# Attention loops: six weight splits moved from GpSimd to VectorE, and exponentials ahead of the probability copy on ScalarE

**Trace summary.** How to read it: one execution, slowest core, us unless ns; L and a number is a source line. 1 busy time by engine, 2 the same in 40 slices (tenths; PEclk the granted TensorE clock), 3 DMA queues, 4 the chain that set the end, 5 groups by cost and what they waited for, 6 DMA issues and landing times.

```text
span 793.8 us, 12695 instructions
## 1 busy us (share of the span) xinstructions
PE 776.1 (98%) x5133; PEld 679.3 (86%) x5133; DVE 513.3 (65%) x753; ACT 405.3 (51%) x649; POOL 232.8 (29%) x186
## 2 busy tenths in 40 slices
PE   7999999999999999999999999998999999999996
PEld 6889988999888889987778888987887888888885
DVE  4756864764547657865557965766678776777453
ACT  5754436534565545344335545717766555556341
POOL 3031895570742000036009910126002111011010
PEclk9999999999999999999999999999999999999999
DMA  8997895387721554654545556430363656655651
GB/s 218 213 266 217 208 207 150 82 193 170 167 81 51 187 173 147 213 171 147 158 136 158 179 195 185 135 132 2 119 220 127 199 186 210 187 176 172 220 177 54
DMA packets 77821, 130.72 MB, mean 165 GB/s; under 512 B 4414, under 2 KB 28210, under 8 KB 77634
## 3 DMA queue, kind: packets, MB, share of 16 engines
q1 hardware_dynamic: 76418, 125.00, 54.4%
q0 software_dynamic: 1200, 4.83, 1.9%
q10 hardware_dynamic: 144, 0.07, 0.0%
HBM read 128.82 MB, written 1.06 MB: 164 GB/s over the span
## 4 chain that ended last, share of the span: by engine, by line
PE 94%; DVE 2%; ACT 2%; issue 1%; DMA 1%; POOL 0%; DVEq 0%; SPq 0%; POOLq 0%; ACTq 0%
PE ps L1508 15%; PE ps L1516 15%; PE ps L1512 15%; PE ps L1548 10%; PE ps L1527 6%; PE ps L1531 6%; PE ps L1535 6%; PE ps L1552 5%; PE ps L1615 2%; PE ps L1634 2%; PE ps L1647 1%; PE ps L1646 1%; PE ps L1645 1%; PE ps L1925 1%; PE ps L1790 1%
## 5 line engine op out<-in xcount | busy, mean ns | idle before, releaser
L914 DVE TENSOR_TENSOR w_lo<-stage,w_hi 128x1024 fp32r<-128x1024 f32 x226 | 296.1, 1329 | 164.8 <-ACT w_hi L627 164.4
L627 ACT ACTIVATE w_hi<-stage 128x1024 fp32r<-128x1024 f32 x232 | 242.5, 1061 | 237.1 <-PE ps L1516 116.8
L1508 PE MATMUL ps<-w_hi,act_t 128*128 128x512 f32 (+1 forms) x376 | 102.5, 396 | 3.1 <-issue 2.6
L1516 PE MATMUL ps<-w_lo,act_t 128*128 128x512 f32 (+1 forms) x376 | 99.6, 388 | 1.0 <-issue 1.0
L1548 PE MATMUL ps<-act_t,w_hi 128*128 128x512 f32 x352 | 88.3, 393 | 0.7 <-DVE act_t L951 0.7
L1508 PEld LDWEIGHTS ps<-w_hi,act_t 128*128 128x128 f32 x376 | 68.4, 189 | 18.5 <-issue 5.7
L1516 PEld LDWEIGHTS ps<-w_lo,act_t 128*128 128x128 f32 x376 | 70.2, 190 | 15.7 <-issue 1.2
L1512 PE MATMUL ps<-w_hi,act_t 128*128 128x512 f32 (+1 forms) x312 | 82.3, 387 | 0.0
L1548 PEld LDWEIGHTS ps<-act_t,w_hi 128*128 128x128 f32 x352 | 63.3, 189 | 12.1 <-issue 0.9
L1512 PEld LDWEIGHTS ps<-w_hi,act_t 128*128 128x128 f32 x312 | 58.0, 189 | 12.0
L1527 PE MATMUL ps<-act_t,w_hi 128*128 128x256 f32 x416 | 58.8, 284 | 0.0
(11 more groups left out here) (364 smaller groups left out, 1195.4 us busy)
## 6 DMA issues: line engine op xcount, KB each, us to landing
stage<-in_even_w_in SPq DMA_DIRECT2D x64, 512.0 KB, 5.7
stage<-in_odd_w_in SPq DMA_DIRECT2D x48, 512.0 KB, 4.2
stage<-in_w_gate_up SPq DMA_DIRECT2D x44, 512.0 KB, 4.6
stage<-in_w_down SPq DMA_DIRECT2D x22, 512.0 KB, 4.5
stage<-in_even_w_out SPq DMA_DIRECT2D x16, 512.0 KB, 4.3
stage<-in_odd_w_out SPq DMA_DIRECT2D x16, 512.0 KB, 4.1
stage<-in_w_in SPq DMA_DIRECT2D x10, 512.0 KB, 3.7
stage<-in_w_out SPq DMA_DIRECT2D x8, 512.0 KB, 4.9
```

The source lines that it names most:

```text
L627: nc.scalar.activation(w_hi[:, u % RING, :], stage[:, u % RING, :], ACT.Copy).then_inc(hi_ready, 1)
L914: nc.vector.tensor_tensor(w_lo[:, u % RING, :], stage[:, u % RING, :], w_hi[:, u % RING, :].bitcast(F32), ALU.subtract).then_inc(lo_ready, 1)
L1508: mm(out[:, b, :], a_hi(k)[:, tok[b]], hi[:, i, :], start=(k == 0), stop=False)
L1516: ins = mm(out[:, b, :], a_hi(k)[:, tok[b]], lo[:, i, :], start=False, stop=(k == k_tiles - 1))
```

**Starting point.**

- time, median of 3 runs (us): 795.62 (794.69 to 798.08)
- profiled execution's own time (us): 795.62
- its span (us): 793.8
- TensorE busy / weight loads busy: 98% / 86%
- VectorE / ScalarE / GpSimd busy: 65% / 51% / 29%
- granted TensorE clock: 0.996

**Reference program.**

```python
z = rms_norm(x, g_norm) @ w_in            # qa ka va ga fa qb kb vb gb
ya = forgetting_attention(hA(qa), hA(ka), hA(va), log_f)
yb = dilated_attention(hB(qb), hB(kb), hB(vb))
y = concat([ya * silu(ga), yb * silu(gb)])
return x + y @ w_out
# within an attention, for each head:
p = softmax(q @ k.T * scale + bias)       # 256 x 256, causal
out = p @ v
```

**Patch.** GpSimd's `split_lo` and its semaphore go. VectorE's `split_lo` takes the six units in turn, one behind the work of heads 4, 8 and 12 of each attention. In ScalarE's attention loop the exponentials of head n are issued ahead of the copy of head n-2. The two waits on `wait_lower`, in SyncE's stream and in TensorE's, become waits on the one semaphore `lo_ready`.

```diff
+SPLIT_HEADS = (4, 8, 12)
...
-        lower_by_pool = [last_unit[v] + 1 + i for v in (("va", 1), ("vb", 1)) for i in range(3)]
...
                     if u >= RING:
-                        wait_lower(sp_eng, u - RING)
+                        sp_eng.wait_ge(lo_ready, u - RING + 1)
...  (GpSimd)
-            split_lo(0)
-            split_lo(1)
             scale_gates(0)
-            split_lo(2)
...
-            split_lo(3)
-            split_lo(4)
             scale_gates(2)
-            split_lo(5)
             scale_gates(3)
...  (ScalarE)
                 for n in range(16 * half + 2, 16 * half + 16):
+                    exponentials(n)
                     if copied_by_act(n - 2):
                         copy_prob_act(n - 2)
-                    exponentials(n)
                     if n == 16 * half + 2:
                         ahead((v, 1))
...  (VectorE, split_lo)
-                    if u in lower_by_pool:
-                        continue
...  (VectorE, the loop over heads, behind score_max, copy_prob, invert and gate_heads)
+                    if i in SPLIT_HEADS:
+                        split_lo(last_unit[v] + 2 + SPLIT_HEADS.index(i))
...  (TensorE)
-                wait_lower(pe, chunks[name][0] + j)
+                pe.wait_ge(lo_ready, chunks[name][0] + j + 1)
```

More of the change, by code:

```diff
@@ L251, in build @@
         landed = [sem(f"unit_landed_{i}") for i in range(RING)]
-        hi_ready, lo_ready, lo_ready_pool, unit_used = sem("hi_ready"), sem("lo_ready"), sem("lo_ready_pool"), sem("unit_used")
+        hi_ready, lo_ready, unit_used = sem("hi_ready"), sem("lo_ready"), sem("unit_used")
         drained = [sem("chunk_drained_even"), sem("chunk_drained_odd")]
@@ L318, in build @@
         SPLIT = (1, 2, 6, 8)
-        lower_by_pool = [last_unit[v] + 1 + i for v in (("va", 1), ("vb", 1)) for i in range(3)]
-        def wait_lower(eng, u):
-            if u in lower_by_pool:
-                eng.wait_ge(lo_ready_pool, lower_by_pool.index(u) + 1)
-            else:
-                eng.wait_ge(lo_ready, sum(i not in lower_by_pool for i in range(u + 1)))
         def copied_by_act(n):
@@ L469, in times_a @@
                 return ins
[L471 to L475, removed]
             def scale_gates(g):
```

**Effect.** The kernel now needs 1.3% more time.

The changed kernel takes 805.32 us (803.68 to 807.30) against 796.85 us (794.69 to 799.47) for the kernel before: some 8.5 us slower. The ratio on record is 1.0126, with a 95% interval of 1.0083 to 1.0169; the two medians alone, of four runs each, stand at 1.0106. All 20 executions on record of the changed kernel lie between 803.58 and 815.53 us, with a median of 806.0, and even the fastest is above the slowest of the kernel before (799.47). The profiled execution took 803.58 us, its span is 801.8 us (793.8 before), at a granted clock of 0.996 as before. TensorE is busy 776.6 us, before 776.1, so its busy time hardly moved while the span grew.

What follows compares the result with a forecast made beforehand. The prediction took TensorE, busy 98% of the span, as the bound. Eight copies, each delaying the product 0.85 us, added 6.8 us to the kernel before, giving 802.4 us, range 799.3 to 805.0.

Steps and rivals of the forecast that it cites:

- the attention loops are TensorE's and almost free of waits: Two attention loops: TensorE hardly waits; its waits for ScalarE's copies, 0.8 us in all, bound any gain.
- the split's move off GpSimd gains nothing: Six w_lo subtractions, 2.37 us each on GpSimd, prepare weights read only after the attention; moving them shortens nothing on the path.
- its cost on VectorE hides behind the stall: At heads 4, 8, 12 splits delay maxima some 1.2 us, within the time TensorE loses waiting for ScalarE's copy.
- the later stretches give nothing back: After the attention loops: the stretches are TensorE's own and return none of the lost time.
- taking all eight alike, 8 x 0.85 = 6.8 us: ScalarE's four copies in each of two loops: each delays TensorE's product 0.85 us, as worked out for head 6.
- The strongest way to the other side: Attention loops: earlier exponentials let TensorE run ahead, removing 0.8 us of waits, 794.8 us; faster by over 0.5%: chance 0.05.

**Why the direction and the mechanism were right and the size was not.**

**The main cause.** The attention loops got longer because of the order on ScalarE, which works its instructions off in the order in which they are issued. The change puts the exponentials of head n+2 ahead of the copy of head n's turned probabilities, and those exponentials need a maximum that VectorE has not made yet. TensorE, which sets the time, then stands and waits for the copy. With this order put into the kernel before, and nothing else changed, the two attention loops took 27.35 and 27.41 us; with the whole change they took 27.36 and 27.43, and before 23.43 and 23.50. TensorE's wait for ScalarE's copies grew from 0.8 to 7.3 us in both. So the 7.86 us that the loops lost are the order's. They are nearly all of the 8.5 us between the measured times; the other 0.6 us are less than what either kernel varies from run to run (794.69 to 799.47 us before, 803.68 to 807.30 after).

**That the attention loops are TensorE's and almost free of waits was right.** There was next to nothing to win there. The prediction put the wait for ScalarE's copies in the two loops at 0.8 us in all; 0.2 us of that stand in a later attention, so the loops had some 0.6 us. There was something to lose on any engine that feeds TensorE just in time. Its busy time shows almost none of the loss: 776.1 us before, 776.6 after. The Trainium skill, "Perfetto Trace Analysis", section Identifying the Most-Contended Engine, calls matmul busy share a poor measure of how near a kernel is to its roofline. No run here tests that; the share went from 98% to 97% as the span grew, and it was the wait for one line that told the cause.

**That the split's move off GpSimd gains nothing, and that its cost on VectorE hides behind the stall, was right.** With the splits moved and ScalarE's old order kept, the loops took 24.83 and 24.90 us, 1.40 us each more than before, 1.2 us of it in waits of TensorE for VectorE's maxima. With both parts of the change the loops are no longer than with the order alone. The splits are hidden only because the other part is worse.

**That the later stretches give nothing back was nearly right.** The stretch between the loops is 72.49 us in both traces. Behind the second loop the profiled execution after is 1.24 us shorter, and ahead of the first it is 1.38 us longer. The traces show where: TensorE begins the forget gate's matmuls at 58.36 us in place of 57.00, after a wait of 1.38 us for their weight split, and the kernel before has an idle stretch of 1.05 us at 523 us, with no releaser in the profile, that the changed kernel lacks. No experiment followed these two; the first varied from none to 3.6 us among the five traces (last section).

**The step that failed was the size of the one cost in the sum: "taking all eight alike, 8 x 0.85 = 6.8 us".** It measured 7.86 us. ScalarE copies heads 0, 2, 6 and 10 of each loop, and 0.85 us is the delay that the prediction worked out for the copy of head 6, the only one that it read from rows. By the start of the product that reads each copy, counted from the loop's start, the first loop lost 0.98 us at head 0, 0.78 at head 2, 0.87 at head 6, 1.19 at head 10 and 0.11 behind it: 3.93 us, or 0.98 for each copy where 0.85 was taken. Head 6 came out as forecast, 0.87. But the stall at head 6 also cost something behind it, which the sum left out: from the product of head 6 to the next scores TensorE took 0.71 us before (140.92 to 141.63) and 0.82 after (144.93 to 145.75). These 0.11 us are counted in head 10's 1.19, and head 10's own are the 0.11 behind it. At head 0 the copy had no slack: TensorE waited 0.25 us for it already before. Why head 2 cost less, no run shows. Head 10 was the largest miss, and its rows stood in the trace of the kernel before (start us, us, engine, instruction):

```profile
144.64 1.22 DVE L1118 TENSOR_TENSOR gate_a<-ps,gate_a 128x1024 f32<-128x1024 f32 x1
...
146.00 0.49 ACT L737 ACTIVATE prob_t<-ps 128x384 f32<-128x384 f32 x1 [0.73 <-PE ps L1634]
...
146.11 0.29 DVE L1101 CUSTOM_DVE_ANT_0 prob<-ps,big 128x128 f32<-128x128 f32 x1
...
146.76 0.33 PE L1645 MATMUL ps<-v,prob_t 128*128 128x64 f32 x2
```

VectorE gates eight heads (144.64) ahead of the maximum of head 12. That maximum is there at 146.40, when the copy of head 10 has already begun, at 146.00. Before, the copy did not depend on it; now it does, and the arithmetic of head 6 (the exponentials 0.90 us, the copy 0.47, the step to the product 0.04) gives 146.40 + 0.90 + 0.47 + 0.04 = 147.81 in place of 146.76, 1.05 us and not 0.85. With the 0.11 us from behind head 6 that is 1.16 of the measured 1.19. With the gating put off to behind head 15 TensorE's wait for this copy fell from 0.93 to 0.69 us, the same as at head 6.

**The rest of the miss is the base.** The forecast of 802.4 us stood on 795.62 us, the median of three runs; the kernel before measured 796.85 us over four. 6.8 us above that is 803.65 us. So the 2.9 us by which the measured 805.32 us exceed the forecast are 1.2 from the base, 1.1 from the loops and 0.6 of spread; they lie 0.3 us above the range's upper end of 805.0. The base is no matter of the mechanism: three runs were too few to fix it to a microsecond.

**The strongest way to the other side, a time of 794.8 us, did not happen.** The earlier exponentials did not let TensorE run ahead, since it needs the copy of head n sooner than the exponentials of head n+2. Those of head 8 were there in time before: they ended by 141.44 us, and TensorE began to turn head 8 at 142.49.

**What to carry to other kernels.**

On an engine that works in order, swapping two instructions gives the second one all the waits of the first. Ask what the instruction now in front waits for, and how much slack the one behind it had; here, at head 6, it was 0.26 us against an extra 0.9 us of exponentials and the wait for a maximum. Work out such a term for every place where it occurs, not once times the count, since what else stands in the feeding engine's order differs from place to place. And a part of a change that seems free beside another may only be hidden by it: test each part alone.

**What the runs showed of the hardware that was not expected.**

Early in the kernel, long before the loops, TensorE waits for a small weight split of the forget gate (`wf_lo`), which VectorE makes behind the splits of the streamed weights. In the five profiled executions this wait was none in the kernel before, 1.4 us with the whole change, 0.2 with the order alone, 3.6 with the moved splits alone and 3.2 with the first gating put off. The two without a lasting wait are the two in which GpSimd keeps its splits, but those begin nearly 70 us later, and one execution each doesn't tell a cause from chance; no run tested it.

The two longest of these waits were followed by a lower clock. With the gating put off, TensorE stood idle for 3.15 us, and from 58 to 64 us the granted clock is 0.50, the lower of its two levels (1.2 GHz), and 1.00 again from 66 us. With the moved splits alone it is 0.50 from 60 to 64 us, behind an idle stretch of 3.62 us. The forget gate's 24 matmuls took 5.49 us in both, against 3.11 us in the kernel before. In the other three traces the clock there is 1.00, also behind the wait of 1.38 us. These two executions began their first loop 3.97 and 4.74 us later than the kernel before.

That is as large as the differences that were studied here, so the loops' own lengths, which agreed to 0.02 us between the order alone and the whole change, were the better measure.
